# A hybrid RG-LRU and dilated-attention layer on 8 cores: the order of the projection slots changed, with the scan's gate product on VectorE and its square on ScalarE

**Trace summary.** The page is one execution under the profiler, slowest core; times in us unless marked ns, Lnnn a source line. Parts: engine busy times, 40 slices in busy tenths (PEclk is TensorE's granted clock), DMA queues, the critical chain, the costliest instruction groups (busy, mean ns, idle before and its releaser), DMA issues.

```text
span 565.7 us, 11487 instructions; the slowest of 8 cores (561.5 to 565.7 us)
## 1 busy us (share of the span) xinstructions
PE 417.3 (74%) x4149; PEld 230.1 (41%) x4180; DVE 360.7 (64%) x475; ACT 329.6 (58%) x478; POOL 139.2 (25%) x124
## 2 busy tenths in 40 slices
PE   0024799675898757768877787378999999569993
PEld 0024344332434323333333333266776777324441
DVE  1477466465458999996977537676777778233442
ACT  3201577858587464367545777766887888323331
POOL 0040000011021110111011111244352444306665
PEclk9999999868799998899988999587999999879997
DMA  7999950222004220753000006154000000308885
GB/s 216 339 299 201 185 150 0 68 82 70 6 1 76 75 75 0 150 126 97 2 0 1 1 1 224 74 84 70 3 3 4 3 2 5 113 1 261 302 300 215
DMA packets 15638, 54.93 MB, mean 97 GB/s; under 512 B 1632, under 2 KB 3808, under 8 KB 13920
## 3 DMA queue, kind: packets, MB, share of 16 engines
q1 hardware_dynamic: 12816, 45.81, 25.4%
q0 software_dynamic: 2768, 8.39, 9.2%
HBM read 52.10 MB, written 10.49 MB: 111 GB/s over the span
## 4 chain that ended last, share of the span: by engine, by line
PE 39%; DVE 22%; ACT 17%; issue 12%; DMA 5%; SPq 2%; POOL 1%; DVEq 1%; POOLq 0%; ACTq 0%
PE ps L662 9%; PE ps L627 9%; PE ps L599 7%; PE ps L521 6%; DMA big<-w_ada 5%; DVE big L988 3%; DVE big L1002 3%; DVE big L1026 3%; PE ps L516 3%; DVE big L1028 2%; ACT L740 2%; PE ps L502 2%; ACT big L682 2%; ACT big L740 1%; DVE big L998 1%
## 5 line engine op out<-in xcount | busy, mean ns | idle before, releaser
L521 PE MATMUL ps<-big 128*128 128x512 bf16 x374 | 95.8, 409 | 26.7 <-DVE big L1028 24.0
L834 ACT ACTIVATE big<-ps 128x1024 bf16<-128x1024 f32 x76 | 75.2, 1018 | 14.2 <-PE ps L599 13.5
L1089 DVE TENSOR_TENSOR big<-big 128x1024 bf16<-128x1024 bf16 x76 | 68.0, 923 | 15.6 <-ACT big L834 14.2
L627 PE MATMUL ps<-big 128*64 128x32 bf16 (+2 forms) x1784 | 72.1, 242 | 5.1 <-ACT big L763 1.8
L521 PEld LDWEIGHTS ps<-big 128*128 128x128 bf16 x384 | 38.8, 104 | 77.4 <-issue 42.9
L502 PE MATMUL ps<-big 128*128 128x512 bf16 x247 | 58.7, 389 | 9.8 <-ACT big L694 9.4
L662 PE MATMUL ps<-big 128*128 128x512 bf16 x251 | 57.0, 385 | 6.0 <-DVE big L1110 4.5
L599 PE MATMUL ps<-big 64*128 64x32 bf16 (+1 forms) x984 | 51.3, 251 | 12.9 <-ACT big L834 8.6
L627 PEld LDWEIGHTS ps<-big 128*64 128x64 bf16 x1784 | 52.0, 122 | 16.9 <-issue 13.3
L410 POOL TENSOR_TENSOR big<-big 128x512 bf16<-128x512 f32 x16 | 20.1, 1254 | 135.5 <-DVE big L1002 135.5
L478 PE MATMUL ps<-big 128*128 128x128 bf16 x128 | 13.5, 286 | 50.6 <-DVE big L898 39.6
(11 more groups left out here) (111 smaller groups left out, 657.2 us busy)
## 6 DMA issues: line engine op xcount, KB each, us to landing
big<-x SPq DMA_DIRECT2D x32, 512.0 KB, 5.7
big<-w_ada SPq DMA_DIRECT2D x8, 1024.0 KB, 19.9
out<-big SPq DMA_DIRECT2D x16, 512.0 KB, 3.8
big<-w_att POOLq DMA_DIRECT2D x4, 1024.0 KB, 14.0
big<-w_ada SPq DMA_DIRECT2D x8, 512.0 KB, 4.9
big<-vscr SPq DMA_DIRECT2D x2, 2048.0 KB, 9.8
big<-w_lru POOLq DMA_DIRECT2D x8, 256.0 KB, 28.6
vscr<-big SPq DMA_DIRECT2D x1, 2048.0 KB, 13.3
```

Source lines behind the costliest of these rows:

```text
L521: ins = pe.matmul(o, lhsT=hT[:, kc, i * 128:(i + 1) * 128], rhs=W_[:, kc, :], start=(kc == 0), stop=(kc == 7))
L627: ins = pe.matmul(of, lhsT=lh, rhs=rh, start=fresh[what, a], stop=False, skip_group_check=True)
L834: act.activation(out=Pt[pt], in_=view(ps[:, sb_ * 512:sb_ * 512 + 1], [[512, 2], [1, 512]]), func=AF.Exp, scale=0.125).then_inc(sem("a_e"), 1)
L1089: dve.tensor_tensor(out=pv, in0=pv, in1=mview, op=ALU.mult).then_inc(sem("v_p"), 1)
```

**Timings so far.**

- time, median of 3 runs: 569.16 us (568.85 to 570.41)
- the profiled execution: 567.6 us; its span is 565.7 us on the slowest core (561.5 to 565.7)
- TensorE busy: 417.3 us (74%)
- VectorE busy: 360.7 us (64%)
- ScalarE busy: 329.6 us (58%)
- GpSimd busy: 139.2 us (25%)
- first projection starts, last xa or ga projection ends: about 60 us, about 340 us
- mean of VectorE's second input product (line 991), 75 to 300 us: 1172 ns
- TensorE's wait for the rotary (line 521 behind 1028): 24.0 us in 8 waits

**Reference program.**

```python
def rg_lru(x, w_a, b_a, w_x, b_x, lam):
    B, S, C = x.shape
    xb = x.reshape(B, S, N_LRU_BLOCKS, LRU_BLOCK)
    r = jax.nn.sigmoid(jnp.einsum('bshi,hij->bshj', xb, w_a).reshape(B, S, C) + b_a)
    i = jax.nn.sigmoid(jnp.einsum('bshi,hij->bshj', xb, w_x).reshape(B, S, C) + b_x)
    log_a = -LRU_C * r.astype(jnp.float32) * jax.nn.softplus(-lam.astype(jnp.float32))
    a = jnp.exp(log_a)
    mult = jnp.sqrt(-jnp.expm1(2.0 * log_a))
    u = mult * (i * x).astype(jnp.float32)

    def combine(left, right):
        a_l, b_l = left
        a_r, b_r = right
        return a_l * a_r, a_r * b_l + b_r

    _, h = lax.associative_scan(combine, (a, u), axis=1)
    return h.astype(x.dtype)
...
def reference(x, c, positions, w_ada, b_ada, norm_pre, norm_post, w_in, ...):
...
        mod = jnp.einsum('bd,de->be', jax.nn.silu(c), w_ada[l]) + b_ada[l]
        shift, scale, gate = jnp.split(mod, 3, axis=-1)
        h = rms_norm(x, norm_pre[l]) * (1.0 + scale[:, None, :]) + shift[:, None, :]

        proj = jnp.einsum('bsd,de->bse', h, w_in[l])
        xa, ga, q, k, v, gb = jnp.split(proj, SPLIT_IDX, axis=-1)

        xa = causal_depthwise_conv(xa, conv_w[l], conv_b[l])
        ya = rg_lru(xa, w_rg_a[l], b_rg_a[l], w_rg_x[l], b_rg_x[l], lru_lambda[l]) * jax.nn.silu(ga)
        ya = rms_norm(ya, norm_rec[l])

        heads = lambda t: t.reshape(B, S, N_HEADS, HEAD_DIM)
        qh = (rotary(heads(q), positions) * HEAD_DIM ** -0.5).transpose(0, 2, 1, 3)
        kh = rotary(heads(k), positions).transpose(0, 2, 1, 3)
        vh = heads(v).transpose(0, 2, 1, 3)
        outs, lses = zip(*[dilated_attention(qh, kh, vh, w, d) for (w, d) in DILATED_PATTERNS])
        wts = jax.nn.softmax(jnp.stack(lses, axis=0), axis=0)
        att = jnp.einsum('pbhs,pbhsd->bhsd', wts, jnp.stack(outs, axis=0))
        yb = att.transpose(0, 2, 1, 3).reshape(B, S, D_ATT).astype(x.dtype) * jax.nn.silu(gb)
        yb = rms_norm(yb, norm_att[l])

        mix = jnp.einsum('bse,ed->bsd', jnp.concatenate([ya, yb], axis=-1), w_out[l])
        x = x + gate[:, None, :] * rms_norm(mix, norm_post[l])
    return x

```

**Modification.** FILL is laid out anew: every slot holds two q or k blocks (before, between none and four), with two v or g blocks in most slots, three in slots 5, 6, 14 and 15, and none in slots 7 and 8. The q or k blocks stand first and third. XN_SLOT and XT_SLOT move the last token group by one slot, and the loads of the k and g weights are issued at other slots. The product of the scan with its gate moves from GpSimd to VectorE, and the square of it from GpSimd to ScalarE; the buffers are laid out to fit, so II has two buffers instead of three and SGA three instead of four. ScalarE writes the first modulated tokens before the second Sin, and VectorE writes its share of them before the sine tables and the second wrap of the angles. The sum of squares on TensorE stands behind all fills of its slot.

```diff
--- before.py
+++ after.py
@@ -39,19 +39,21 @@
 
 
 
-FILL = [[("v", 2 * s), ("q", 2 * s), ("v", 2 * s + 1), ("q", 2 * s + 1)] for s in range(4)]
-FILL += [[("v", 8 + i) for i in range(4)], [("v", 12 + i) for i in range(4)], [("q", 8 + i) for i in range(4)]]
-FILL += [[("k", 2 * i), ("q", 12 + 2 * i), ("k", 2 * i + 1), ("q", 13 + 2 * i)] for i in range(2)]
-FILL += [[("k", 4 + i) for i in range(4)]]
-FILL += [[("k", 8 + 2 * i), ("g", 2 * i), ("k", 9 + 2 * i), ("g", 2 * i + 1)] for i in range(4)]
-FILL += [[("g", 8 + i) for i in range(4)], [("g", 12 + i) for i in range(4)]]
+FILL = [[("q", 2 * s), ("v", 2 * s), ("q", 2 * s + 1), ("v", 2 * s + 1)] for s in range(5)]
+FILL += [[("q", 10 + 2 * s), ("v", 10 + 3 * s), ("q", 11 + 2 * s), ("v", 11 + 3 * s), ("v", 12 + 3 * s)] for s in range(2)]
+FILL += [[("q", 14), ("q", 15)], [("k", 0), ("k", 1)]]
+FILL += [[("k", 2 + 2 * s), ("g", 2 * s), ("k", 3 + 2 * s), ("g", 2 * s + 1)] for s in range(5)]
+FILL += [[("k", 12 + 2 * s), ("g", 10 + 3 * s), ("k", 13 + 2 * s), ("g", 11 + 3 * s), ("g", 12 + 3 * s)] for s in range(2)]
 NS = 16
 
 QK = [f for slot in FILL for f in slot if f[0] in "qk"]
 QKI = {f: i for i, f in enumerate(QK)}
-XN_SLOT = {0: 1, 2: 2, 3: 3}
-XT_SLOT = {1: 1, 3: 2, 4: 3}
+XN_SLOT = {0: 1, 2: 2, 4: 3}
+XT_SLOT = {1: 1, 3: 2, 5: 3}
 GN_SLOT = 11
+
+PROJ = [(s, p) for s in range(NS) for p in range(2 + len(FILL[s]))]
+PROJI = {sp: n for n, sp in enumerate(PROJ)}
 
 
 def build_program():
@@ -128,7 +130,7 @@
         o_WX = alloc(2 * 2048)
         o_WA = alloc(2 * 2048)
         o_cs = alloc(NB * 32 + NB * 64)
-        o_LT = alloc(4 * 516 + 2 * 512 + 4 * 256 + 4 * 256 + 512 + 2 * 256 + 3 * 512)
+        o_LT = alloc(4 * 516 + 2 * 512 + 3 * 256 + 4 * 256 + 512 + 2 * 256 + 2 * 512)
         o_QT = alloc(4 * S // 2)
         o_KT = alloc(4 * S // 2)
         o_V = alloc(NB * 512 // 2)
@@ -143,17 +145,14 @@
         o_t = o_LT + 4 * 516
         T1 = f32v(o_t, 512)
         T2 = f32v(o_t + 512, 512)
-        SGA = [b16v(o_t + 1024 + i * 256, 512) for i in range(4)]
-        SQ = [b16v(o_t + 2048 + i * 256, 512) for i in range(4)]
-        RBC = f32v(o_t + 3072, 512)
-        QR = [b16v(o_t + 3584 + i * 256, 512) for i in range(2)]
+        SGA = [b16v(o_t + 1024 + i * 256, 512) for i in range(3)]
+        SQ = [b16v(o_t + 1792 + i * 256, 512) for i in range(4)]
+        RBC = f32v(o_t + 2816, 512)
+        QR = [b16v(o_t + 3328 + i * 256, 512) for i in range(2)]
+        A2 = [f32v(o_t + 3840 + i * 512, 512) for i in range(2)]
 
         o_R = o_yT + 4096
-        XC = [f32v(o_R + i * 512, 512) for i in range(2)]
-        II = [f32v(o_R + 1024 + i * 512, 512) for i in range(3)]
-        RR = [f32v(o_R + 2560 + i * 512, 512) for i in range(2)]
-        AA = [f32v(o_R + 3584, 512), f32v(o_t + 4096, 512)]
-        A2 = [f32v(o_t + 4608 + i * 512, 512) for i in range(2)]
+        XC, II, RR, AA = [[f32v(o_R + (2 * g + i) * 512, 512) for i in range(2)] for g in range(4)]
         QT = b16v(o_QT, 4 * S).rearrange("p (j t) -> p j t", j=4)
         KT = b16v(o_KT, 4 * S).rearrange("p (j t) -> p j t", j=4)
         V1 = b16v(o_V, NB * 512).rearrange("p (b h m) -> p b h m", b=NB, h=8)
@@ -220,9 +219,12 @@
 
 
 
+        def pbank(s, p):
+            return bank(2 + PROJI[s, p] % 4)
+
         def projection_read(n):
 
-            s, p = n // 6, n % 6
+            s, p = PROJ[n]
             if p < 2:
                 return ("a_xa", s + 1) if p == 0 else ("a_ga", s + 1)
             kind, i = FILL[s][p - 2]
@@ -399,37 +401,19 @@
                 pool.memset(XA[cj][:, 0:4], 0.0).then_inc(sem("p_xa0"), 1)
 
 
-            def lru_out(s):
-                tc, cj = s // 4, s % 4
-                y = yT[:, cj, tc * 512:(tc + 1) * 512]
-                pool.wait_ge(sem("v_scan"), s + 1)
-                pool.wait_ge(sem("a_ga"), s + 1)
-                if s == 0:
-                    pool.wait_ge(sem("v_trig"), 3)
-                    pool.wait_ge(sem("v_const"), 2)
-                pool.tensor_tensor(out=y, in0=II[s % 3], in1=SGA[s % 4], op=ALU.mult).then_inc(sem("p_y"), 1)
-                pool.wait_ge(sem("p_y"), s + 1)
-                if tc >= 1:
-                    pool.wait_ge(sem("t_ss"), tc)
-                pool.tensor_tensor(out=SQ[cj], in0=y, in1=y, op=ALU.mult).then_inc(sem("p_sq"), 1)
-
-
             def tail(s):
                 X = XA[s % 4]
                 pool.wait_ge(sem("v_conv"), 4 * s + 4)
                 pool.tensor_copy(out=X[:, 1:4], in_=X[:, 513:516]).then_inc(sem("p_tail"), 1)
 
-            for s in range(NS + 3):
-                if s == 6:
+            for s in range(NS):
+                if s == 7:
                     pool.wait_ge(sem("t_v"), NB)
                     load_w("k")
-                if s == 9:
+                if s == 8:
                     pool.wait_ge(sem("t_qk"), QKI["q", 15] + 1)
                     load_w("g")
-                if s >= 3:
-                    lru_out(s - 3)
-                if s < NS:
-                    tail(s)
+                tail(s)
 
             pool.wait_ge(sem("v_qr"), len(QK))
             pool.wait_ge(sem("v_u"), 2 * NS)
...
@@ -541,7 +525,7 @@
 
 
             def lru_ss(tc, b):
-                pe.wait_ge(sem("p_sq"), 4 * tc + 4)
+                pe.wait_ge(sem("a_sq"), 4 * tc + 4)
                 if b == 0:
                     pe.wait_ge(sem("a_ri"), 2 * (4 * tc + 5) + 1)
                 for cj in range(4):
@@ -575,10 +559,10 @@
                     for h in range(2):
                         gate_sum(h)
                 if s < NS:
-                    fill(s, 2)
+                    for p in range(2, len(FILL[s])):
+                        fill(s, p)
                     if s >= 6 and (s - 6) % 4 == 0:
                         lru_ss((s - 6) // 4, 0)
-                    fill(s, 3)
                     for i in here(s):
                         qk_transpose(i)
 
@@ -697,11 +681,11 @@
             x_square(0)
             act.wait_ge(sem("v_ang"), 9)
             act.activation(out=SN, in_=ANG, func=AF.Sin).then_inc(sem("a_sin"), 1)
+            act.wait_ge(sem("v_g1"), 3)
+            hT_even(0)
             act.wait_ge(sem("v_ang"), 14)
             act.wait_ge(sem("v_trig"), 2)
             act.activation(out=SN, in_=ANG, func=AF.Sin).then_inc(sem("a_sin"), 1)
-            act.wait_ge(sem("v_g1"), 3)
-            hT_even(0)
 
 
             def evac_xa(s):
@@ -711,25 +695,23 @@
                     act.wait_ge(sem("p_xa0"), 4)
                 else:
                     act.wait_ge(sem("p_tail"), s - 3)
-                act.activation(out=X[:, 4:516], in_=bank(2 + (6 * s) % 4), func=AF.Copy).then_inc(sem("a_xa"), 1)
+                act.activation(out=X[:, 4:516], in_=pbank(s, 0), func=AF.Copy).then_inc(sem("a_xa"), 1)
 
             def silu_ga(s):
                 act.wait_ge(sem("t_ga"), s + 1)
-                if s >= 4:
-                    act.wait_ge(sem("p_y"), s - 3)
-                act.activation(out=SGA[s % 4], in_=bank(2 + (6 * s + 1) % 4), func=AF.Silu).then_inc(sem("a_ga"), 1)
+                if s >= 3:
+                    act.wait_ge(sem("v_y"), s - 2)
+                act.activation(out=SGA[s % 3], in_=pbank(s, 1), func=AF.Silu).then_inc(sem("a_ga"), 1)
 
 
             def lru_gates(s):
                 cj = s % 4
                 act.wait_ge(sem("t_gate"), 2 * s + 1)
                 if s >= 2:
-                    act.wait_ge(sem("v_scan"), s - 1)
+                    act.wait_ge(sem("v_y"), s - 1)
                 act.activation(out=RR[s % 2], in_=bank(0), func=AF.Tanh, scale=0.5, bias=smc(SM_HB + cj)).then_inc(sem("a_ri"), 1)
                 act.wait_ge(sem("t_gate"), 2 * s + 2)
-                if s >= 3:
-                    act.wait_ge(sem("p_y"), s - 2)
-                act.activation(out=II[s % 3], in_=bank(1), func=AF.Tanh, scale=0.5, bias=smc(SM_HB + 4 + cj)).then_inc(sem("a_ri"), 1)
+                act.activation(out=II[s % 2], in_=bank(1), func=AF.Tanh, scale=0.5, bias=smc(SM_HB + 4 + cj)).then_inc(sem("a_ri"), 1)
 
 
             def lru_decay(s):
@@ -756,6 +738,13 @@
                 act.wait_ge(sem("a_ln"), 2 * s + 1)
                 act.activation(out=B, in_=B, func=AF.Exp, scale=0.5, bias=smc(SM_LNH)).then_inc(sem("a_ln"), 1)
 
+            def lru_square(s):
+                tc, cj = s // 4, s % 4
+                act.wait_ge(sem("v_y"), s + 1)
+                if tc >= 1:
+                    act.wait_ge(sem("t_ss"), tc)
+                act.activation(out=SQ[cj], in_=yT[:, cj, tc * 512:(tc + 1) * 512], func=AF.Square).then_inc(sem("a_sq"), 1)
+
             def lru_rstd(tc, b):
                 act.wait_ge(sem("t_ss"), tc + 1)
                 if tc >= 1:
...
@@ -799,8 +788,10 @@
                 if s < NS:
                     evac_xa(s)
                 if s >= 1:
-                    evac_v(s - 1, (2, 3))
-                    silu_gb(s - 1, (2, 3))
+                    evac_v(s - 1, range(2, len(FILL[s - 1])))
```

(40 more changed lines are left out.)

**Outcome.** The kernel now needs 0.75% more time.

The changed kernel took 572.98 us against 569.16 us (medians of 13 runs each), a ratio of 1.0075 (95% interval 1.0057 to 1.0093): slower by three quarters of a per cent, where 558 us had been forecast, in a range of 549 to 568 us. The ratio leaves out a slower state, in which some executions of either kernel ran several per cent longer.

The account below looks back on a forecast made before the run. No single engine was taken to bound most slots, but a 17.6 us loop over ScalarE, VectorE and projections; VectorE set the middle ones at 19.7. Terms -3 -8 -10 +8 +2 = -11 gave 558 us, range 549 to 568.

Parts of the forecast that it names:

- term for the last two slots: Slots 14 and 15: seven projections, and the last k block's rotary before attention, cost 2 us.
- The second Sin leaves the path of the first tokens: Start: first modulated tokens written about 5 us earlier; counted as 3 us gained, since the second Sin delays the first evacuation.
- The input products get fast without GpSimd beside them: All 16 slots: VectorE's input products lose their excess beside GpSimd, gate product mostly hidden; 0.5 us each, 8 us gained.
- Slots 6 to 9 gain 10 us: Middle slots, set by VectorE, fall from about 19.7 to 17 us each: 10 us gained.
- Slots 4 and 5, now with four blocks, lose 8 us: Slots 4 and 5, so far without q or k, get four blocks, about 2 us of VectorE each: 8 us lost.
- The strongest way to the other side: Late first x and weight transfers; ScalarE's square and later gate-buffer release lengthen the 17.6 us loop 0.8; about 573 us; slower 0.13.

**Why the prediction was wrong.**

**The main cause.** The forecast was 569 us less 11, and it had no term for TensorE's clock. Two things that the new slot order does turned a gain into a loss. Removed from the changed kernel, with the rest kept, the order gives back 18.2 us (554.79 instead of 572.98 us). About half of that is TensorE's clock, and half is time that the order itself costs at both ends of the projection slots. The clock's half is shown by the operands: the changed kernel on zeroed tokens, with the same instructions, takes 563.12 us, 9.9 us less, while the kernel before on zeroed tokens takes 568.04 us, no different from its run on real data. Without the clock the change would have been a gain of 4.9 us, and 563 us lies inside the forecast's range of 549 to 568. So the step that failed first is the rate of the matmuls, which the forecast left as it had been. The second is its term for the last two slots. The forecast had the order at nothing net (10 us gained, 8 and 2 lost), and at full clock it cost 8.3 us: the last two slots, put at 2 us, cost 8.3 by themselves, and what was lost in front of slot 7 was won back behind it.

**The clock.** The forecast left the matmuls at the rate of the kernel before (clock 0.97 from 240 to 300 us on its slowest core) and never asked what denser work would do to it. In the changed kernel all eight cores are granted 0.81 of full speed, between the two levels of 1.2 and 2.4 GHz (0.50 and 1.00 in the rows), from 236 us on. Eight matmuls then take 2.10 us instead of 1.73, TensorE is busy for 59.3 of 60 us, and the three slots behind the tenth scan take 48.5 us instead of 46.8 on zeros. That is still less than the 52.7 us of the kernel before; half of what the clock takes, 4.9 us, it takes in the last two slots, which hold seven projections each. The Trainium skill, "TensorE: Matmul & The Clock Gate", section "Seeing it yourself", tells of such a third state, a limit on peak current that takes a whole die to 13/16 of the clock (0.8125) once three of its cores run dense matmuls, and that operands of zeros do not trip. The rows agree on the figure and on the zeros. They don't agree that it takes a whole die: in the timed execution of the changed kernel of 571.89 us, cores 0, 1, 6 and 7 had mean clocks of 0.89 to 0.91 and ended at 555.5 to 561.3 us, their neighbours on the same dies had 0.85 to 0.87 and ended at 568.0 to 570.4. In 8 of the 13 executions one or two such pairs of neighbours had 0.89 to 0.92, and they ended at 554.6 to 561.9 us, just as the cores on zeros did (555.0 to 561.8). So these cores, on real data, are as fast as was forecast; the metric is the slowest core. The warning stood in the trace of the kernel before: its cores 6 and 7 were granted 0.79 from 240 to 300 us, and still ended with the others (565.2 against 565.7 us), since TensorE had slack (core 6):

```profile
240.00:300.00 60.00, 56.37 (x213) 23.52 (x212) 45.40 (x63) 37.57 (x55) 7.33 (x9) 0.79 0.21 53
```

Busy 56.4 of 60 us at that clock, it had 3.6 us left in 60. That is about all that slots with as many projections could still gain at this clock, an estimate that the 48.5 us bear out.

**Where the order itself costs.** The starts of three marks on the slowest core of each profile, in us:

| | fifth scan | thirteenth scan | first scores | span |
|---|---|---|---|---|
| changed kernel, old order | 182.2 | 322.6 | 340.8 | 553.3 |
| changed kernel on zeros | 193.2 | 324.2 | 350.7 | 561.7 |
| changed kernel | 192.7 | 327.4 | 358.8 | 571.2 |
| changed kernel, last slots put back | 193.3 | 328.2 | 347.9 | 561.3 |

Taken as differences, second row against first: up to the fifth scan the new order loses 11.0 us, then gains 9.4 back in the middle slots, and loses 8.3 in the last ones. Third row against second, the clock adds 3.7 us in the middle (193.2 to 324.2 is 131.0 us, 192.7 to 327.4 is 134.7), 4.9 in the last slots and 1.4 behind them. With the last slots alone put back (four k blocks in slot 8, no seventh projection anywhere behind slot 6), the way from the thirteenth scan to the first scores is 19.7 us: 6.8 less than on zeros, at the same clock.

The distances from the fifth scan to the thirteenth and on to the first scores agree between the cores of a kernel within 3 us, in the changed kernel within 0.5. The 11.0 us before it are less sure: cores of one kernel start that scan up to 4 us apart, and by the medians of the cores the loss is 7.4 us.

**Point by point.**

- "The second Sin leaves the path of the first tokens, 3 us": right in kind and too small. With it beside the scan's product and square the kernel took 554.79 us, without it 559.34, so 4.5 us (in the old order; beside the new one it was not tried alone).
- "The input products get fast without GpSimd beside them, and the gate product hides in VectorE's waits, 8 us": right. They took 688 and 692 ns instead of 1437 and 1172, and the product and square alone gained 8.3 us (559.34 against 567.61).
- "Slots 6 to 9 gain 10 us by spreading the q and k blocks": right in size for the middle as a whole, at full clock. From the fifth scan to the thirteenth 9.4 us were gained on zeros, but 5.7 at the clock that was granted (134.7 us instead of 140.4 with the old order). It comes from slots 7 to 9: TensorE took 58.0 us for them in the old order, 48.5 on zeros, 50.1 in the changed kernel.
- "Slots 4 and 5, now with four blocks, lose 8 us": about right in size, but not in place, and with more in front. From one slot's gate matmuls to the next, TensorE took 45.9 us for slots 4 and 5 on zeros against 42.7 with the old order, and 20.2 against 15.3 for slot 6. Slot 4 itself began 5.4 us later (127.9 against 122.5 us; 2.6 by the medians of the cores), and for slots 0 to 3, where v and q changed places, the forecast had nothing. Part of this may be that swap: ScalarE's wait for a v projection rose from 11.2 to 25.0 us in 7 waits between 60 and 215 us. But its wait for transposed q blocks fell from 15.7 to 3.8 us in the same stretch, and the swap was not tried by itself.
- "Seven projections in slots 14 and 15 and a late k block, 2 us": the term most mis-sized of those that the sum had, 8.3 us on zeros and 13.2 at the granted clock. The forecast put the added projections and the rotary together at less than the 3.5 us that two sets of eight matmuls take. Slots 14 and 15 took TensorE 37.2 us on zeros (304.8 to 342.0) instead of 29.5 (304.9 to 334.4). TensorE on zeros, in slot 15 and behind it:

```profile
331.24 1.89 PE L486 MATMUL ps<-big 128*128 128x512 bf16 x8 [2.60 <-DVE big L1028]
...
342.05 1.94 PE L524 MATMUL ps<-big 128*128 128x512 f32 x4
349.09 0.59 PE L512 MATMUL ps<-big 128*128 128x128 bf16 x4 [5.11 <-DVE big L1032]
350.73 0.93 PE L583 MATMUL ps<-big 64*128 64x128 bf16 x14 [1.05 <-ACT big L778]
```

and with the old order:

```profile
327.53 7.07 PE L501 MATMUL ps<-big 128*128 128x512 bf16 x32
334.44 1.88 PE L525 MATMUL ps<-big 128*128 128x512 f32 x4
340.77 0.40 PE L584 MATMUL ps<-big 64*128 64x128 bf16 x8 [4.45 <-ACT big L715]
```

A wait of 2.6 us for the rotary stands inside the slot, and behind the last gates the scores come after 8.7 us (342.05 to 350.73) instead of 6.3, because the last k block goes through VectorE, TensorE and ScalarE before attention may begin.

- The strongest way to the other side, "the first transfers land too late and ScalarE's extra work lengthens the loop by 0.8 us, about 573 us": the number came by luck, the mechanism did not. The first tokens were written 5.3 us sooner, and with the product and square alone the slots without other work fell from 17.6 to 15.0 us.

**What stays open.** Why the limit began at 236 us is not settled. The changed kernel with the last slots put back, which has four k blocks in slot 8 instead of two, has waits of 1.07 and 0.37 us in that stretch and kept a clock of 1.00, so the gap-free run of TensorE that begins at 228.4 us, behind the slot of four projections, may be the start; but that kernel also moved every later k and g block. Such a run does not decide it alone. On zeros TensorE ran with no gap from 228.9 to 249.9 us at 1.00. In the kernel before, cores 6 and 7 fell to 0.81 at 222 us, behind 9 us of matmuls with no gap; core 0 has the same stretch from 213.7 us and kept 1.00. On core 6 (start:end, length, PE busy, granted clock, DMA):

```profile
215.00:220.00 5.00, 5.00 (x31) 1.00 0.00 0
220.00:225.00 5.00, 3.58 (x17) 0.87 0.46 75
225.00:230.00 5.00, 4.38 (x17) 0.81 0.98 197
```

Nor was tried what the order would be worth with v first in its pairs.

**What to carry to other kernels.**

When a change makes matmuls denser on many cores, don't carry over the old clock: look in the trace for the cores that already show a reduced one, and see how much idle time TensorE has left there, for that is about all there is to gain while it lasts. Test it with zeroed operands in both kernels; the difference of the differences is the clock's share. And even load across slots is only worth something inside the loop: the first slots wait for other things, and whatever is put last, a seventh projection or one more block to rotate, stands bare before the next stage.

**What the runs showed of the hardware.**

- TensorE had three levels of granted clock, 0.50, 0.81 and 1.00. In the changed kernel the middle one came within 3 us on all eight cores and stayed some 115 us, but for a few near 335 us. With zeroed tokens, in either kernel, it held on none of the eight cores.
- It is not shared by all cores of a die: the neighbours 0 and 1, or 6 and 7, often escaped together while others of their die did not. In the profile of the kernel before, cores 6 and 7 stood at 0.79 from 240 to 300 us and cores 4 and 5 at 0.97.
- VectorE's instruction on two f32 operands of 128x512 and a scalar took 1437 ns on average beside a GpSimd multiplication and 688 ns without it. In the kernel before one of them ran from 229.41 to 231.04 us, a GpSimd multiplication from 229.34 to 230.49; the very first, with GpSimd idle, took 691 ns.
